# The states' part of a pair's output over two banks and both halves of the partitions

### What is the reference?

```
S = S * w_t + (S a_t) b_t^T + v_t k_t^T        # S is 64 x 64
y_t = S r_t
```

### What was edited?

The products of odd chunks (1, 3, 5, 7) go to the other half of the partitions, into a first bank, and those of even chunks (2, 4, 6) stay in their half, in a second bank. So head 0 of an odd chunk reads partitions 0 to 63 and writes partitions 64 to 127. VectorE adds the odd chunks with two operations of 64 partitions by 256 values, each of which reads one half and writes the other, and the even chunks with one operation of 128 partitions by 192 values. The plan takes two banks for `yo2`, and the counts of the semaphores follow.

```diff
-        bank("yo2", p)
+        two("yo2", p)
...
-    TWO = {"xm": 2, "sb": 7, "sk": 4, "na": 2, ...
+    TWO = {"xm": 2, "sb": 7, "sk": 4, "yo2": 3, "na": 2, ...
...
             w.wait_ge(S["phi_out"], 2 * p + 2)
             state_ready(p, NC - 2)
-            b = bank("yo2", p)
+            b = [bank("yo2", p, i) for i in range(2)]
             for ch in range(1, NC):
                 for h in range(2):
                     hh = slice(64 * h, 64 * h + 64)
-                    x = mm(b[hh, 64 * ch:64 * ch + 64], PD[hh, ch - 1, :], AR[p % 2][hh, 1, 64 * ch:64 * ch + 64], True, True)
+                    to = 64 * (1 - h if ch % 2 else h)
+                    x = mm(b[1 - ch % 2][to:to + 64, 64 * ch:64 * ch + 64], PD[hh, ch - 1, :], AR[p % 2][hh, 1, 64 * ch:64 * ch + 64],
+                           True, True)
             x.then_inc(S["yo2"])
...
         def outputs_before(p):
             w.wait_ge(S["yo2"], p + 1)
             w.wait_ge(S["yo1_out"], 2 * p + 2)
-            e.tensor_tensor(y2[:, 64:T], y2[:, 64:T], MB[plan.M.at["yo2", p]][:, 64:T],
-                            ALU.add).then_inc(S["yo2_out"])
+            odd_chunks, even_chunks = pair_banks("yo2", p)
+            by_two = lambda z: z.rearrange("p (c g x) -> p c g x", g=2, x=64)
+            for h in range(2):
+                here, there = (slice(64 * z, 64 * z + 64) for z in (h, 1 - h))
+                y = by_two(y2[here, :])[:, :, 1, :]
+                e.tensor_tensor(y, by_two(odd_chunks[there, :])[:, :, 1, :], y, ALU.add).then_inc(S["yo2_out"])
+            y = by_two(y2)[:, 1:4, 0, :]
+            e.tensor_tensor(y, by_two(even_chunks[:])[:, 1:4, 0, :], y, ALU.add).then_inc(S["yo2_out"])
...
         def group_square(p):
-            w.wait_ge(S["yo2_out"], p + 1)
+            w.wait_ge(S["yo2_out"], 3 * p + 3)
```

More of the change, by code:

```diff
@@ L1050, in out_of @@
         return S[kind + "_out"], N(*user)
-    TWO = {"xm": 2, "sb": 7, "sk": 4, "na": 2, "gv": 2, "t1": 2, "xt": 2, "xu": 2, "uw": 2, "pd": 2, "phi": 2, "yo1": 2}
+    TWO = {"xm": 2, "sb": 7, "sk": 4, "yo2": 3, "na": 2, "gv": 2, "t1": 2, "xt": 2, "xu": 2, "uw": 2, "pd": 2, "phi": 2, "yo1": 2}
     for n, s in enumerate(x for x in plan.steps if x[0] in ("rs", "hn", "kk", "tn")):
```

### What did one profiled run look like?

The page is one execution under the profiler, slowest core; times in us unless marked ns, Lnnn a source line. Parts: engine busy times, 40 slices in busy tenths (PEclk is TensorE's granted clock), DMA queues, the critical chain, the costliest instruction groups (busy, mean ns, idle before and its releaser), DMA issues.

```text
span 1483.5 us, 26651 instructions
## 1 busy us (share of the span) xinstructions
PE 1446.6 (98%) x11374; PEld 1157.1 (78%) x11374; DVE 794.9 (54%) x1266; ACT 555.4 (37%) x942; POOL 225.9 (15%) x161
## 2 busy tenths in 40 slices
PE   7999999989999999999999999999999999999999
PEld 6877777666888888888888866767788888888887
DVE  5665676764563544536643457587554443443343
ACT  6544534552422221212532356555343222232221
POOL 0233333301200000000110001322112210220120
PEclk9999999999999999999999999999999999999999
DMA  8311111201323233332222232221232332333222
GB/s 331 114 30 46 31 31 45 74 3 59 99 86 102 97 100 93 106 93 92 94 91 86 81 111 79 89 68 58 86 99 93 101 104 87 100 97 103 85 86 99
DMA packets 39334, 130.89 MB, mean 88 GB/s; under 512 B 4272, under 2 KB 5296, under 8 KB 39216
## 3 DMA queue, kind: packets, MB, share of 16 engines
q1 hardware_dynamic: 39216, 129.18, 27.3%
HBM read 127.07 MB, written 2.10 MB: 87 GB/s over the span
## 4 chain that ended last, share of the span: by engine, by line
PE 87%; DVE 4%; issue 2%; ACT 2%; POOLq 0%; POOL 0%; DVEq 0%; ACTq 0%
PE bank L1089 85%; PE bank L1489 1%; PE bank L1203 1%; DVE slab L1819 0%; ACT kbr L2382 0%; ACT slab L2351 0%; DVE T L1924 0%; ACT Whi L2135 0%; PE bank L1279 0%; DVE Wlo L1685 0%; PE bank L1446 0%; DVE AR L1869 0%; DVE AR L1865 0%; DVE Xi L1931 0%; DVE ta L1868 0%
## 5 line engine op out<-in xcount | busy, mean ns | idle before, releaser
L1089 PE MATMUL bank<-Hhi,Whi 128*128 128x512 f32 x912 | 371.2, 407 | 8.7 <-DVE Wlo L1685 8.1
L1089 PE MATMUL bank<-Hlo,Whi 128*128 128x512 f32 x912 | 357.5, 392 | 0.0
L1089 PE MATMUL bank<-Hhi,Wlo 128*128 128x512 f32 x912 | 357.4, 392 | 0.0
L2135 ACT CAST Whi<-Wraw 128x1024 fp32r<-128x1024 f32 (+1 forms) x216 | 223.8, 1037 | 197.2 <-PE bank L1089 194.8
L1685 DVE TENSOR_TENSOR Wlo<-Wraw,Whi 128x1024 fp32r<-128x1024 f32 (+1 forms) x180 | 230.4, 1280 | 123.3 <-ACT Whi L2135 123.2
L1089 PE MATMUL bank<-Uhi,Whi 128*128 128x512 f32 x736 | 289.3, 393 | 1.6 <-DVE tmpb L1788 1.3
L1089 PE MATMUL bank<-Ulo,Whi 128*128 128x512 f32 x736 | 286.5, 389 | 0.0
L1089 PE MATMUL bank<-Uhi,Wlo 128*128 128x512 f32 x736 | 286.5, 389 | 0.0
L1089 PEld LDWEIGHTS bank<-Hhi,Whi 128*128 128x128 f32 x912 | 172.1, 189 | 56.8 <-issue 12.6
L1089 PEld LDWEIGHTS bank<-Hlo,Whi 128*128 128x128 f32 x912 | 172.2, 189 | 37.2
L1089 PEld LDWEIGHTS bank<-Hhi,Wlo 128*128 128x128 f32 x912 | 172.5, 189 | 33.0 <-issue 1.2
(11 more groups left out here) (292 smaller groups left out, 1556.4 us busy)
## 6 DMA issues: line engine op xcount, KB each, us to landing
Wraw<-in_wts SPq DMA_DIRECT2D x208, 512.0 KB, 3.5
bA<-in_biasA SPq DMA_DIRECT2D x12, 256.0 KB, 2.7
Wraw<-in_wts SPq DMA_DIRECT2D x8, 384.0 KB, 3.1
x<-in_xT SPq DMA_DIRECT2D x8, 256.0 KB, 4.5
x_rows<-in_xN SPq DMA_DIRECT2D x2, 1024.0 KB, 8.1
X<-in_xT SPq DMA_DIRECT2D x2, 1024.0 KB, 6.6
out<-X SPq DMA_DIRECT2D x8, 256.0 KB, 2.0
bB<-in_biasB SPq DMA_DIRECT2D x4, 384.0 KB, 3.0
```

The lines of the kernel that those rows point to most:

```text
L1089: return e.matmul(o, lhsT, rhs, start=start, stop=stop, skip_group_check=True)
L2135: e.copy(Wsp[k][0][:, 0:width], Wraw[k][:, 0:width]).then_inc(S["whi"])
```

### What were the times without the change?

| | |
|---|---|
| median of three runs | 1484.77 us (1482.9 to 1485.26) |
| the profiled execution | 1485.25 us |
| its span | 1483.5 us |
| TensorE busy | 1446.6 us, 98% |
| weight loads of TensorE | 1157.1 us, 78% |
| VectorE busy | 794.9 us, 54% |
| ScalarE busy | 555.4 us, 37% |
| GpSimd busy | 225.9 us, 15% |

### What was expected?

TensorE, busy 98% of the span, was taken as the bound. 2.04 (pairs 0 to 3) + 0.38 (pair 4) + 0.18 (pair 5) = 2.6 us on the median 1484.77 gave 1487.4 us, range 1484.3 to 1490.2.

### Faster or slower?

Change in run time: +0.24%.

| | before | after |
|---|---|---|
| median of 17 runs each | 1483.5 us (1480.78 to 1485.66) | 1486.42 us (1485.1 to 1490.06) |
| ratio, 95% interval | | 1.0024 [1.0017, 1.0031] |
| the profiled execution, its span | 1485.25, 1483.5 us | 1485.63, 1483.8 us |
| VectorE busy | 794.9 us | 799.2 us |

The kernel became slower by 0.24%, which is 3.6 us (2.5 to 4.6; the two medians stand 2.9 apart). That is about what a measurement can tell from no change, and a little more than the 2.6 us forecast. TensorE's passes became cheaper, 0.68 us for 0.99 in each of pairs 0 to 3, and the kernel still loses: they were moved behind a wait.

A forecast was written before the change was run, and what follows sets the result against it.

The forecast's parts named there:

- The bounds beside the sum: Range given for the forecast's own time from its terms' bounds: 1486.4 to 1488.6 us.
- The second bank: Pairs 0 to 3: `AR,PD` waits for the read of `T`, making `kk` 0.51 us late in each, +2.04 us.
- VectorE's adds: Three operations replacing one of 0.60 us take 0.88+0.03+0.35 = 1.26 us, or 1.01 if the first two overlap.
- Their cover in pairs 0 to 3: VectorE's extra 0.66 us costs nothing there, as `kn` and the square `z` still end in time.
- Pair 4: No second-bank wait, but the adds end at 334.85 instead of 334.47 us: +0.38 us on the path.
- Pair 5: Banks free; passes 0.57 us instead of 1.03, but y ends later and TensorE waits for `z`: +0.18 us.
- swallowed: Rival (a): the 0.51 us shift vanishes in TensorE's 0.96 us wait before the gate's product, giving 1485.3 us; chance 0.12.
- overlap: Rival (b) said the four quarters don't overlap in TensorE's `AR,PD` passes: 4.9 us slower, 1489.7 us; chance 0.07.
- clock: Rival (c): the longer TensorE wait lowers the granted clock; one fall makes 1489.1 us, four 1494; chance 0.09.
- pulled apart: Rival (d): VectorE's slab shift and GpSimd's split separate, `T` is read 1.88 us earlier, giving 1481.9 us; chance 0.05.
- The share given to a change too small to tell: Chance of no measurable change, 0.56, against 0.40 slower and 0.04 faster, with the line at about 0.2%, 3.0 us.

The follow-up runs named there:

- the bank alone: Kernel before, with two banks taken for `yo2` but only the first used, products and single add unchanged: 1486.76 us, ratio 1.0022.
- The adds alone: Kernel before, one bank and its passes kept, but three VectorE adds, each in its own half of the partitions: 1483.94 us, ratio 1.0005.

### Why was the prediction right, and where it was off?

The time came out as forecast in kind and nearly in size: +3.6 us measured (2.5 to 4.6), +2.6 predicted, with 3.3 to be found in the trace (0.65 in each of four pairs, 0.40 and 0.29 in the last two). The time itself, 1487.4 forecast and 1486.42 measured, came out lower because the three runs known then had a median 1.27 above that of the 17. The bounds beside the sum don't follow from its terms, which give about 1486.5 to 1489.

- **The second bank: right, its size too small.** That `AR,PD` would wait for the read of `T`, idle by more than 1.1 us, and push `kk` behind it is what the earlier trace rows and the deal of the banks gave, and the bank alone shows it. The term of 0.51 us for each pair measured 0.65. It was taken from `C,Xi`, 0.58 for 32 passes, and the loads were put at some 0.45 us, where 0.57 was measured. 28 passes of `AR,PD` need 0.65 from first load to `kk`'s, and from pass to pass 143.68-143.06 = 0.62. The pace was right: by the starts of the single passes, `C,Xi` and `AR,PD` both go at four passes in 58 ns, and the old `AR,PD` of pairs 0 to 3 at two in 58. What the scaled row leaves out are the two ends. The row follows other small passes without a wait; behind a wait `C,Xi` itself takes 335.24-334.61 = 0.63 to its successor, 0.05 more (the group at 334.61 is in the earlier trace rows, this is the line behind it):

```profile
335.24 0.66 PE L1089 MATMUL bank<-kn,vm 128*64 128x128 f32 x8
```

And chunk 7 has no even chunk beside it: its two products use only two quarters, so the last four passes start as two and two, which makes 45 ns more than four at once. 0.51+0.05+0.05 is 0.61, for 0.62 measured. (Pair 5 has 0.61 as well, behind passes of another shape and without a wait; why its start costs the same isn't shown.) The loads also began 0.52 us after the start of `T`, where `kk`'s began 0.46 after it.
- **VectorE's adds: right.** 0.88+0.03+0.35 was priced, 0.88+0.03+0.36 measured. The rule of the Trainium skill, VectorE: DVE Perf Modes, section "Two Vector instructions with no wait between them", speaks of the partition at which operands start, not of crossing from one half to the other. The adds alone bear it out: in their own half the two operations of 64 partitions still take 0.86, and the third begins 0.04 later.
- **Their cover in pairs 0 to 3: right.** `z` ended at 145.72, `C,z` began at 146.28 without a wait. In the experiment with the adds alone the distance of the pairs didn't move.
- **Pair 4: right**, +0.40 for +0.38. The wait of `xt` grew from 0.35 to 0.60, and the rest lies in front of it.
- **Pair 5: right in sign**, +0.29 for +0.18. The passes were counted 0.46 us shorter, 0.57 for 1.03; they came out 0.35 shorter, at 0.68, and the adds began 363.96-363.23 = 0.73 after their start, not 0.62.

The rivals: the shift was not *swallowed* at the gate's product, as the first table above shows: the distance grew by all of it, and the gate's product still stands 0.95 us. The four quarters do *overlap*, 0.57 us of loads for 0.91. The *clock* stayed at 1.00 from 140 to 284 us, though TensorE now idles 1.23 us in each pair; from 300 to 350 it fell in both profiles (mean 0.97 before, 0.94 after). And GpSimd's split still lies on the shift of the slab (2.38 and 2.61 us), so nothing was *pulled apart*.

The share given to a change too small to tell was the largest, and the measured 0.24% lies just beyond the 0.2% line drawn there. Its interval, 0.17 to 0.31%, takes in the line, so on which side the change lies isn't settled; the 3.3 us of the trace are 0.22%, and without the missing 0.14 us in four pairs they would lie below it.

### What carries over to other kernels?

Ask of a second buffer who held it last, not whether it is free on average: on an engine that works through its queue in order, a bank asked for 1.4 us before it is free turns all the work behind it late, and cheaper passes can't pay for that. Where buffers are dealt out in turn, look at each wait of the bottleneck engine for one that another buffer, read a little earlier, would not have; one other bank for `kk` was worth more here than the reshaped products. Price a group that will start behind a wait from a row that starts behind one. And when two profiled spans agree although the stages don't, compare the stage's own distances and look for a fall of the clock elsewhere; compare times at the same mean clock where the record has it.

### What did the runs show of the hardware that was not expected?

- Two additions of 64 partitions by 256, one on each half, take 0.86 us reading their own half and 0.88 reading the other: crossing the halves itself costs 0.02 us; splitting by halves costs more, as one addition of 128 by 256 takes 0.42 (`Xi` at 145.95).
- Passes of 64 x 64 over four quarters go at four in 58 ns, in `AR,PD` as in `C,Xi`, and at two in 58 ns over two quarters on the diagonal (kernel before, pairs 0 to 3). The means over a group, 0.62 us for 28 and 0.58 for 32, differ by its ends: a start behind a wait (0.05 us more in `C,Xi`) and products left over that don't fill the four quarters.
- The granted clock falls at different places in executions of nearly the same program: before at 850 to 900 us (0.93), after not there. The runs of the kernel before have means from 0.995 to 0.999. The waits of 1.23 us between dense work in pairs 0 to 3 never brought it down in the changed kernel's profile.
